# Retention decode in a hybrid decoder kernel: the first partial product of the query goes to SBUF instead of PSUM, and two PSUM banks take turns

## The chip, the cores and the metric

The kernel runs on one core of one Trainium2 chip. The metric is the device time of one execution in microseconds. Each time given is the median of three runs; the core has a tensor engine (TensorE, PE in the profile, PEld for its weight loads), a vector engine (VectorE, DVE), a scalar engine (ScalarE, ACT), GpSimd (POOL) and SyncE (SP). Each runs its own sequence of instructions in order, and they wait for one another on semaphores.

## The reference, cut to what matters

One inference step of four layers (retention, pooling, dilated attention, retention), each followed by a SwiGLU FFN, for a prompt of 256 positions and 8 samples of one position each. The change is in the retention layers, and there in the part of the samples. Per sample and head a state matrix S of 256 x 512 is read from HBM, updated, written back and read out by the query:

```python
def step(s, inp):
    qc, kc, vc = inp
    ...
    o = (jnp.einsum('bnhm,bmhv->bnhv', a, vc)
         + jnp.einsum('bnhk,bhkv->bnhv', qc, s) * xi[None, :, :, None])
    s = g_c[None, :, None, None] * s + jnp.einsum('bmhk,bmhv->bhkv', kc * zeta[None, :, :, None], vc)
    return s, o
...
o = (o - mu) * lax.rsqrt(var + GN_EPS)
o = o.reshape(B, L, hv) * jax.nn.silu(g.astype(jnp.float32))
return o.astype(xn.dtype) @ w_out, s
```

For one sample this is S' = gamma S + k v^T, and its output is q^T S', a row of 512 numbers. After that comes a group norm over each head's 512 outputs. There are 8 samples and 4 heads, so 32 states of 512 KB in each of the two retention layers.

## The kernel before

All matrix products run as sums of three products of rounded parts (high by high, high by low, low by high). A weight unit of 128 x 2048 numbers is loaded by SyncE into `raw` (3 buffers). ScalarE writes its high part (`hi`, line 419), GpSimd in the retention layers the low part (`lo`, line 1322), and TensorE multiplies (`proj`, lines 1418, 1419 for the high part, 1425 for the low one): 32 matmuls and then 16 of 264 columns. `hi` of unit u+3 waits until TensorE is through with unit u, and `lo` follows `hi`.

A retention layer has four heads of six units each (q, k, two of v, two of the gate), and then eight units of the output projection. The samples of head h-1 are worked off during the first four units of head h, two per unit, and those of the last head during the first units of the output projection. The samples have numbers n = 0 to 31 in a layer, and g counts on over both layers. Per state, by five engines:

- ScalarE loads it into one of five buffers `st` (`load_to`, line 499, which waits until the state that had the buffer is stored and read out, `t_ready`), and scales it by gamma (`scale_to`, line 507).
- TensorE spreads v of this sample over 128 partitions into PSUM bank 2 of `mix` (`spread`, line 1520). It waits until the update of the state before has read that bank.
- VectorE adds k v^T, two operations (`update`, line 992).
- ScalarE stores the state (`store`, line 524) and multiplies its upper half by q into PSUM bank 3 (`t_first`, line 518). It waits until VectorE is through with the bank, `t_ready` of the state before.
- VectorE multiplies the lower half and adds (`t_last`, line 1001), into `tq` in SBUF. It waits until TensorE has read `tq` of the state before, `qs_done`.
- TensorE sums over the partitions (`query`, line 1529), in a position two samples after the `spread` of this state.

TensorE's `spread` and `query` stand inside `proj`, after its first 16 matmuls and after 8 of its last 16 (`between`). When the last sample of a head is through, ScalarE copies its outputs (`sample_out`, line 530), VectorE begins the sums of the group norm (`gn_first`, line 1009, `gsq`), and TensorE finishes them in the fifth unit (`gn_mean`, line 1542). In that same unit TensorE turns v around into banks 1, 3 and 2 of `mix`, so these must be free. All of the order is written out by hand in the loops below, for each engine on its own.

## Time and profile before

| | |
|---|---|
| time, median of 3 (lowest to highest) | 2017.72 us (2015.72 to 2018.61) |
| profiled execution, its own time | 2017.72 us |
| its span, first to last instruction | 2015.9 us |
| mean granted TensorE clock | 0.94 |
| TensorE busy | 1848.3 us, 92% |
| VectorE busy | 1081.7 us, 54% |
| ScalarE busy | 910.9 us, 45% |
| GpSimd busy | 781.0 us, 39% |
| DMA | 172 GB/s on average |

Busy times are of each engine by itself, and they overlap. A share of the chain that ended last tells what the end of the program hung on: TensorE 76%, VectorE 11%, DMA 5%, ScalarE 5%. In a timeline row the bracket at the end says how long the engine stood idle before it and who released it. The two retention layers lie at about 30 to 333 us and 1484 to 1788 us.

### The profile page before, as it was taken

The numbers are of one execution on the slowest core, as the hardware profiler recorded it, in microseconds if no ns is written. First come the engines' busy times: TensorE is split into PE (matmuls) and PEld (weight loads), VectorE is DVE, ScalarE is ACT, GpSimd is POOL, SyncE is SP. The second block draws the span as 40 slices with busy tenths as digits, with TensorE's granted clock in tenths as the row PEclk, the third lists the DMA queues.
The fourth block names the chain that finished last, engine by engine and source line by source line (L and its number), as shares of the span: only waits on it lengthen the run. The fifth ranks groups of instructions, "written<-read, shape, count | busy, mean of one in ns | idle before, by whom it ended". The sixth has DMA issues, their size and how long they took to land.

```text
span 2015.9 us, 31964 instructions
## 1 busy us (share of the span) xinstructions
PE 1848.3 (92%) x13864; PEld 1775.1 (88%) x13864; DVE 1081.7 (54%) x1136; ACT 910.9 (45%) x1056; POOL 781.0 (39%) x228
## 2 busy tenths in 40 slices
PE   6998888999849999899999989899989989889998
PEld 6988878999738999898999979899989888789997
DVE  3355654675367763545454552676344556547653
ACT  4554555434334344444343433544455555454443
POOL 3544535445213553332122100345455445254452
PEclk9999989999968999899999976999999999899999
DMA  7757753455423556755445520354567567544552
GB/s 234 242 194 254 272 198 126 147 174 180 128 94 126 168 170 210 207 170 155 143 142 146 153 74 23 125 186 165 194 209 265 204 222 261 188 131 154 192 172 85
DMA packets 305761, 346.80 MB, mean 172 GB/s; under 512 B 7703, under 2 KB 269335, under 8 KB 305615
## 3 DMA queue, kind: packets, MB, share of 16 engines
q1 hardware_dynamic: 257696, 259.84, 40.3%
q10 hardware_dynamic: 47927, 84.93, 11.9%
q8 instruction: 110, 1.80, 0.4%
q14 instruction: 28, 0.23, 0.0%
HBM read 300.17 MB, written 44.82 MB: 171 GB/s over the span
## 4 chain that ended last, share of the span: by engine, by line
PE 76%; DVE 11%; DMA 5%; ACT 5%; issue 3%; ACTq 1%; DVEq 0%; PEldq 0%
PE acc L1418 19%; PE acc L1419 18%; PE acc L1425 18%; DMA out_dram<-st 2%; DMA st<-in_state_ret_dram 2%; PE acc L1446 2%; PE mix L1811 2%; ACT w_hi L419 2%; PE acc L1447 2%; PE mix L1480 1%; DVE gsq L1009 1%; PE acc L1452 1%; PE mix L1772 1%; PE mix L1744 1%; PE mix L1529 1%
## 5 line engine op out<-in xcount | busy, mean ns | idle before, releaser
L1322 POOL TENSOR_TENSOR w_lo<-raw,w_hi 128x2048 fp32r<-128x2048 f32 (+2 forms) x162 | 692.4, 4278 | 766.3 <-ACT w_hi L419 766.3
L1418 PE MATMUL acc<-g_hi,w_hi 128*128 128x264 f32 x2588 | 666.2, 293 | 24.2 <-DVE y L923 11.1
L1419 PE MATMUL acc<-g_lo,w_hi 128*128 128x264 f32 x2588 | 653.0, 288 | 0.0
L419 ACT ACTIVATE w_hi<-raw 128x2048 fp32r<-128x2048 f32 (+3 forms) x260 | 455.7, 1754 | 162.4 <-PE acc L1425 82.4
L879 DVE TENSOR_TENSOR w_lo<-raw,w_hi 128x2048 fp32r<-128x2048 f32 (+2 forms) x98 | 381.3, 3891 | 273.9 <-ACT w_hi L419 273.8
L1418 PEld LDWEIGHTS acc<-g_hi,w_hi 128*128 128x128 f32 x2588 | 496.6, 192 | 35.0 <-issue 24.9
L1419 PEld LDWEIGHTS acc<-g_lo,w_hi 128*128 128x128 f32 x2588 | 497.4, 192 | 1.2
L1425 PE MATMUL acc<-g_hi,w_lo 128*128 128x264 f32 x2588 | 355.6, 289 | 0.0
L1425 PEld LDWEIGHTS acc<-g_hi,w_lo 128*128 128x128 f32 x2588 | 336.7, 193 | 2.2
L1355 POOL TENSOR_TENSOR h_lo<-hid,h_hi 128x528 fp32r<-128x528 f32 x44 | 59.1, 1343 | 326.1 <-ACT h_hi L660 326.1
L1418 PE MATMUL acc<-h_hi,w_hi 128*128 128x264 f32 x664 | 164.1, 284 | 0.0
L1419 PE MATMUL acc<-h_lo,w_hi 128*128 128x264 f32 x664 | 164.1, 284 | 0.0
L657 ACT ACTIVATE silu_gate<-gate 128x528 f32<-128x528 f32 x44 | 28.4, 645 | 285.1 <-DVE gate L1122 285.1
L1418 PEld LDWEIGHTS acc<-h_hi,w_hi 128*128 128x128 f32 x664 | 125.1, 188 | 0.0
L1419 PEld LDWEIGHTS acc<-h_lo,w_hi 128*128 128x128 f32 x664 | 124.9, 188 | 0.0
L1446 PE MATMUL acc<-g_hi,w_hi 128*128 128x264 f32 x224 | 69.2, 331 | 30.9 <-DVE g_lo L891 30.9
L992 DVE SCALAR_TENSOR_TENSOR st<-mix,k_s,st 128x512 f32<-128x512 f32 x128 | 89.8, 744 | 2.8 <-PE mix L1520 2.8
L1001 DVE SCALAR_TENSOR_TENSOR tq<-st,rq,mix 128x512 f32<-128x512 f32 x64 | 47.8, 746 | 80.7 <-ACT mix L518 52.4
L1425 PE MATMUL acc<-h_hi,w_lo 128*128 128x264 f32 x664 | 90.9, 284 | 0.0
L1425 PEld LDWEIGHTS acc<-h_hi,w_lo 128*128 128x128 f32 x664 | 84.7, 188 | 0.1
L507 ACT ACTIVATE st<-st 128x1024 f32<-128x1024 f32 x64 | 67.0, 1050 | 33.5 <-DMA st<-in_state_ret_dram 21.0
L1446 PEld LDWEIGHTS acc<-g_hi,w_hi 128*128 128x128 f32 x224 | 50.5, 225 | 33.9 <-issue 33.6
(215 smaller groups left out, 2457.3 us busy)
## 6 DMA issues: line engine op xcount, KB each, us to landing
raw<-in_w_ffn_in_dram SPq DMA_DIRECT2D x88, 1024.0 KB, 5.3
raw<-in_w_in_ret_dram SPq DMA_DIRECT2D x48, 1024.0 KB, 6.0
raw<-in_w_in_attn_dram SPq DMA_DIRECT2D x36, 1024.0 KB, 5.4
st<-in_state_ret_dram ACTq DMA_DIRECT2D x64, 512.0 KB, 6.5
out_dram<-st ACTq DMA_DIRECT2D x64, 512.0 KB, 5.7
raw<-in_w_ffn_out_dram SPq DMA_DIRECT2D x32, 768.0 KB, 4.5
raw<-in_w_ffn_out_dram SPq DMA_DIRECT2D x32, 640.0 KB, 4.4
raw<-in_w_out_ret_dram SPq DMA_DIRECT2D x16, 1024.0 KB, 6.5
```

Source lines behind the costliest of these rows:

```text
L419: A(w_hi[:, u % SPL, 0:size[u]], raw[:, u % RAW, 0:size[u]], ACT.Copy).then_inc(hi_split, 1)
L507: A(st[:, g % ST], st[:, g % ST], ACT.Copy, scale=GAMMA[n // 8]).then_inc(st_scaled, 1)
L879: TT(w_lo[:, u % SPL, 0:size[u]], raw[:, u % RAW, 0:size[u]], w_hi[:, u % SPL, 0:size[u]].bitcast(F32), ALU.subtract).then_inc(lo_by_dve, 1)
L992: ins = STT(st[:, g % ST, kt, :], mix[:, 2, :], k_s[:, n // 8 % 2, kt, b:b + 1], st[:, g % ST, kt, :], ALU.mult, ALU.add)
L1001: STT(tq[:], st[:, g % ST, 1, :], rq[:, n // 8 % 2, 1, SEQ + b:SEQ + b + 1], mix[:, 3, :], ALU.mult, ALU.add).then_inc(t_ready, 1)
L1322: TT(w_lo[:, u % SPL, 0:size[u]], raw[:, u % RAW, 0:size[u]], w_hi[:, u % SPL, 0:size[u]].bitcast(F32), ALU.subtract).then_inc(lo_by_pool, 1)
L1355: TT(h_lo[:, 2 * j:2 * j + 2, :], hid[:, j % 2], h_hi[:, 2 * j:2 * j + 2, :].bitcast(F32), ALU.subtract).then_inc(h_lo_ready, 1)
L1418: MM(out, wh, x_hi[:, ks[k], :], start=first and k == 0, stop=False)
L1419: MM(out, wh, x_lo[:, ks[k], :], start=False, stop=False)
L1425: ins = MM(acc[:, 2 * (pair % 2) + t, 0:T], w_lo[:, u % SPL, o:o + P], x_hi[:, ks[k], :], start=False, stop=last and k == len(ks) - 1)
L1446: MM(out, wh, g_hi[:, k, :], start=(k == 0), stop=False)
L1447: MM(out, wh, g_lo[:, k, :], start=False, stop=False)
```

## The change

The upper half of the read-out, `t_first`, is written into `tq` in SBUF, and `t_last` adds the lower half to it in place. `t_first` therefore waits for `query` of the state before (`qs_done`) and `t_last` no longer does. The freed bank 3 takes turns with bank 2 for `spread`, which now waits for the update before the last one. Written in another order are: VectorE, with the next `update` ahead of the `t_last` of the state before; ScalarE, with `t_first` of a state behind the load and `hi` that follow it, and the scaling of two states together at the end of a unit; and in the last part the square and the root of the group norm.

```diff
@@ -511,11 +511,9 @@
                     g = 32 * r + n
                     act.wait_ge(st_updated, g + 1)
                     if g:
-                        act.wait_ge(t_ready, g)
+                        act.wait_ge(qs_done, g)
                     b = n % 8
-                    if b == 0:
-                        act.wait_ge(s1_ready, RH * r + n // 8 + 1)
-                    A(mix[:, 3, :], st[:, g % ST, 0, :], ACT.Copy, scale=rq[:, n // 8 % 2, 0, SEQ + b:SEQ + b + 1])\
+                    A(tq[:], st[:, g % ST, 0, :], ACT.Copy, scale=rq[:, n // 8 % 2, 0, SEQ + b:SEQ + b + 1])\
                         .then_inc(t_first_ready, 1)
 
                 def store(n):
@@ -562,11 +560,11 @@
                         if h or s:
                             hi(ub + s + 2)
                         if h:
-                            t_first(n)
+                            if s:
+                                t_first(n - 1)
                             store(n)
                             load_to(n + 5)
-                            scale_to(n + 3)
-                            t_first(n + 1)
+                            t_first(n)
                             store(n + 1)
                             scale_to(n + 4)
                         if s == 3:
@@ -578,6 +576,8 @@
                             A(kz[:], mix[:, 1, :].rearrange("p (c k) -> p c k", c=2), ACT.Copy,
                               scale=zeta[:, h:h + 1]).then_inc(kz_ready, 1)
 
+                    if h:
+                        t_first(8 * h - 1)
                     hi(ub + 6)
                     if h:
                         sample_out(gh - 1, 1 - par)
@@ -620,14 +620,16 @@
                         hi(uo + 2)
                     if b == 5:
                         hi(uo + 3)
-                    t_first(n)
+                    if b:
+                        t_first(n - 1)
+                    if b == 3:
+                        gn_square(3)
+                    if b == 6:
+                        gn_sqrt(3)
                     store(n)
-                    if b == 2:
-                        gn_square(3)
-                    if b == 5:
-                        gn_sqrt(3)
                     load_to(n + 4)
                     scale_to(n + 3)
+                t_first(31)
                 ro_split(3)
                 sample_out(gh, 1)
                 gn_square(3, True)
@@ -989,16 +991,14 @@
                     dve.wait_ge(vb_done, g + 1)
                     dve.wait_ge(st_scaled, g + 1)
                     for kt in range(2):
-                        ins = STT(st[:, g % ST, kt, :], mix[:, 2, :], k_s[:, n // 8 % 2, kt, b:b + 1],
+                        ins = STT(st[:, g % ST, kt, :], mix[:, 2 + g % 2, :], k_s[:, n // 8 % 2, kt, b:b + 1],
                                   st[:, g % ST, kt, :], ALU.mult, ALU.add)
                     ins.then_inc(st_updated, 1)
 
                 def t_last(n):
                     g, b = 32 * r + n, n % 8
                     dve.wait_ge(t_first_ready, g + 1)
-                    if g:
-                        dve.wait_ge(qs_done, g)
-                    STT(tq[:], st[:, g % ST, 1, :], rq[:, n // 8 % 2, 1, SEQ + b:SEQ + b + 1], mix[:, 3, :],
+                    STT(tq[:], st[:, g % ST, 1, :], rq[:, n // 8 % 2, 1, SEQ + b:SEQ + b + 1], tq[:],
                         ALU.mult, ALU.add).then_inc(t_ready, 1)
 
                 def gn_first(h, late=False):
@@ -1043,11 +1043,11 @@
                     for s in range(4):
                         if h:
                             n = 8 * (h - 1) + 2 * s
+                            update(n)
                             if s:
                                 t_last(n - 1)
-                            update(n)
+                            update(n + 1)
                             t_last(n)
-                            update(n + 1)
                         evac(s)
                         if s == 1:
                             dve.wait_ge(acc_read, pb + 2)
@@ -1080,23 +1080,23 @@
                         gn_last(h - 1)
                 gn_first(3)
                 update(24)
+                update(25)
                 t_last(24)
-                update(25)
+                gn_center(3)
+                update(26)
                 t_last(25)
-                update(26)
-                gn_center(3)
-                t_last(26)
                 update(27)
                 gn_second(3)
+                t_last(26)
+                update(28)
                 t_last(27)
-                update(28)
+                update(29)
                 t_last(28)
-                update(29)
-                t_last(29)
                 update(30)
                 gn_inverse(3)
+                t_last(29)
+                update(31)
                 t_last(30)
-                update(31)
                 gn_last(3)
                 t_last(31)
                 gn_first(3, True)
@@ -1515,9 +1515,9 @@
                         pe.wait_ge(sel_ready, r + 1)
                         pe.wait_ge(v_stack_ready, gh + 1)
                         pe.wait_ge(s1_ready, gh + 1)
-                    if g:
-                        pe.wait_ge(st_updated, g)
-                    MM(mix[:, 2, :], sel[:, b:b + 1].broadcast_to([P, P]), v_stack[:],
+                    if g > 1:
+                        pe.wait_ge(st_updated, g - 1)
+                    MM(mix[:, 2 + g % 2, :], sel[:, b:b + 1].broadcast_to([P, P]), v_stack[:],
                        start=True, stop=True).then_inc(vb_done, 1)
 
                 def query(n):
@@ -1591,7 +1591,6 @@
                             pe.wait_ge(kz_ready, gh + 1)
                             if h:
                                 pe.wait_ge(st_updated, 32 * r + 8 * h)
-                                pe.wait_ge(t_ready, 32 * r + 8 * h)
                             for j, bank in enumerate((1, 3)):
                                 for t in range(2):
                                     for c in range(2):
```

The names in the rows that follow: `st` is the state, `tq` the read-out, `mix` PSUM, `rq` the query, `k_s` the key, `w_hi` the high part of a weight unit, `rk` and `rv` what becomes key and value. VectorE in the first two units of the second head, before. Line 992 is `update`, line 1001 `t_last`:

```order
L992 SCALAR_TENSOR_TENSOR st<-mix,k_s,st 128x512 x2
L1001 SCALAR_TENSOR_TENSOR tq<-st,rq,mix 128x512
L992 SCALAR_TENSOR_TENSOR st<-mix,k_s,st 128x512 x2
L1041 TENSOR_TENSOR rq<-acc,rstd_pre 128x528
L1001 SCALAR_TENSOR_TENSOR tq<-st,rq,mix 128x512
L992 SCALAR_TENSOR_TENSOR st<-mix,k_s,st 128x512 x2
L1001 SCALAR_TENSOR_TENSOR tq<-st,rq,mix 128x512
L992 SCALAR_TENSOR_TENSOR st<-mix,k_s,st 128x512 x2
L1041 TENSOR_TENSOR rk<-acc,rstd_pre 128x528
```

And the same place in the changed kernel, where `update` is line 994 and `t_last` line 1001:

```order
L994 SCALAR_TENSOR_TENSOR st<-mix,k_s,st 128x512 x4
L1001 SCALAR_TENSOR_TENSOR tq<-st,rq,tq 128x512
L1041 TENSOR_TENSOR rq<-acc,rstd_pre 128x528
L994 SCALAR_TENSOR_TENSOR st<-mix,k_s,st 128x512 x2
L1001 SCALAR_TENSOR_TENSOR tq<-st,rq,tq 128x512
L994 SCALAR_TENSOR_TENSOR st<-mix,k_s,st 128x512 x2
L1001 SCALAR_TENSOR_TENSOR tq<-st,rq,tq 128x512
L1041 TENSOR_TENSOR rk<-acc,rstd_pre 128x528
```

Two updates now stand together ahead of the first `t_last`, and each later `t_last` has moved one `update` back. Its second tensor is `tq` in SBUF instead of `mix` in PSUM.

ScalarE in the second unit of a head and the beginning of the third, before, with what each row waits for. Line 499 is the load, 419 `hi`, 518 `t_first`, 524 the store, 507 the scaling:

```order
L499 DMA st<-in_state_ret_dram 128x2x512 [waits t_ready,st_stored3]
L419 ACTIVATE w_hi<-raw 128x2048 [waits unit_done,raw_landed0]
L518 ACTIVATE mix<-st,rq 128x512 [waits t_ready,st_updated]
L524 DMA out_dram<-st 128x2x512 [waits st_updated]
L499 DMA st<-in_state_ret_dram 128x2x512 [waits t_ready,st_stored4]
L507 ACTIVATE st<-st 128x1024 [waits st_landed2]
L518 ACTIVATE mix<-st,rq 128x512 [waits t_ready,st_updated]
L524 DMA out_dram<-st 128x2x512 [waits st_updated]
L507 ACTIVATE st<-st 128x1024 [waits st_landed3]
```

And in the changed kernel, where `t_first` is line 516 and the store 522:

```order
L499 DMA st<-in_state_ret_dram 128x2x512 [waits t_ready,st_stored3]
L419 ACTIVATE w_hi<-raw 128x2048 [waits unit_done,raw_landed0]
L516 ACTIVATE tq<-st,rq 128x512 [waits qs_done,st_updated]
L522 DMA out_dram<-st 128x2x512 [waits st_updated]
L499 DMA st<-in_state_ret_dram 128x2x512 [waits t_ready,st_stored4]
L516 ACTIVATE tq<-st,rq 128x512 [waits qs_done,st_updated]
L522 DMA out_dram<-st 128x2x512 [waits st_updated]
L507 ACTIVATE st<-st 128x1024 [waits st_landed2]
L507 ACTIVATE st<-st 128x1024 [waits st_landed3]
```

The rows look much alike, but the first `t_first` behind `hi` is now that of the sample before the unit's first one, and the second that of the unit's first; the one of the unit's second sample has gone behind the next unit's `hi`. Both wait for `qs_done`, and the load ahead of them for `t_ready` as before.

## Rows read from the trace of the kernel before

**Rows 1.** Windows: busy us (instructions) of PE, PEld, DVE, ACT, POOL, granted clock, DMA share, GB/s.

```profile
137.00:202.00 65.00, 58.89 (x434) 54.90 (x433) 36.38 (x42) 34.84 (x37) 29.94 (x7) 0.95 0.68 235
182.00:183.00 1.00, 1.00 (x6) 0.90 (x5) 0.43 (x1) 0.00 (x0) 0.00 (x0) 0.50 1.08 383
```

**Rows 2.** Waits of TensorE from 137 to 202 us: total, times, longest.

```profile
PE mix L1542 <- DVE gsq L1009: 5.0, 1, 5.0
PE mix L1529 <- DVE tq L1001: 0.4, 1, 0.4
```

**Rows 3.** Waits of TensorE from 267 to 335 us.

```profile
PE mix L1529 <- DVE tq L1001: 5.0, 1, 5.0
PE mix L1520 <- DVE st L992: 1.4, 2, 1.1
```

**Rows 4.** Three source lines: duration in ns, shortest/median/longest, first and last start.

```profile
L1001 DVE SCALAR_TENSOR_TENSOR tq<-st,rq,mix x64: 731/748/749, 78.8 to 1754.2; 128x512 f32<-128x512 f32 x64
...
L992 DVE SCALAR_TENSOR_TENSOR st<-mix,k_s,st x128: 736/744/751, 76.3 to 1751.1; 128x512 f32<-128x512 f32 x128
...
L1059 DVE TENSOR_TENSOR q_xi<-rq,tret x8: 418/1748/3932, 46.9 to 1680.3; 128x256 f32<-128x256 f32 x8
```

**Rows 5.** VectorE in order of time: start, length, line, operation.

```profile
143.36 0.75 DVE L1001 SCALAR_TENSOR_TENSOR tq<-st,rq,mix 128x512 f32<-128x512 f32 x1 [3.16 <-ACT mix L518]
...
158.83 0.75 DVE L1001 SCALAR_TENSOR_TENSOR tq<-st,rq,mix 128x512 f32<-128x512 f32 x1 [2.94 <-ACT mix L518]
...
161.43 1.75 DVE L1059 TENSOR_TENSOR q_xi<-rq,tret 128x256 f32<-128x256 f32 x1
...
167.68 0.75 DVE L1001 SCALAR_TENSOR_TENSOR tq<-st,rq,mix 128x512 f32<-128x512 f32 x1 [2.19 <-ACT mix L518]
...
175.34 4.95 DVE L1009 TENSOR_TENSOR gsq<-y 128x528 f32<-128x528 f32 x1 [4.09 <-ACT y L530]
...
293.14 1.75 DVE L1025 RECIPROCAL grstd<-std 128x256 f32<-128x256 f32 x1
```

**Rows 6.** GpSimd in order of time.

```profile
142.83 4.57 POOL L1322 TENSOR_TENSOR w_lo<-raw,w_hi 128x2048 fp32r<-128x2048 f32 x1 [0.26 <-ACT w_hi L419]
...
158.30 4.60 POOL L1322 TENSOR_TENSOR w_lo<-raw,w_hi 128x2048 fp32r<-128x2048 f32 x1 [4.68 <-ACT w_hi L419]
...
175.23 4.49 POOL L1322 TENSOR_TENSOR w_lo<-raw,w_hi 128x2048 fp32r<-128x2048 f32 x1 [3.49 <-ACT w_hi L419]
...
273.10 4.59 POOL L1322 TENSOR_TENSOR w_lo<-raw,w_hi 128x2048 fp32r<-128x2048 f32 x1 [0.89 <-ACT w_hi L419]
```

**Rows 7.** ScalarE in order of time, ACTq its own queue.

```profile
140.85 1.90 ACT L419 ACTIVATE w_hi<-raw 128x2048 fp32r<-128x2048 f32 x1
142.66 0.67 ACT L518 ACTIVATE mix<-st,rq 128x512 f32<-128x512 f32 x1
...
173.25 1.90 ACT L419 ACTIVATE w_hi<-raw 128x2048 fp32r<-128x2048 f32 x1
...
271.13 1.90 ACT L419 ACTIVATE w_hi<-raw 128x2048 fp32r<-128x2048 f32 x1
...
277.35 0.39 ACTq L499 DMA_DIRECT2D st<-in_state_ret_dram  x1
...
281.70 1.06 ACT L507 ACTIVATE st<-st 128x1024 f32<-128x1024 f32 x1 [1.75 <-DMA st<-in_state_ret_dram]
...
287.69 1.06 ACT L507 ACTIVATE st<-st 128x1024 f32<-128x1024 f32 x1 [4.35 <-DMA st<-in_state_ret_dram]
...
291.14 1.28 ACT L541 ACT_TABLE_LOAD   x1
```

**Rows 8.** TensorE in order of time.

```profile
180.43 2.10 PE L1542 MATMUL mix<-gsq,tbase 128*128 128x264 f32 x4 [5.01 <-DVE gsq L1009]
...
272.69 0.95 PE L1529 MATMUL mix<-tbase,tq 128*128 128x1 f32 x8
...
300.37 1.18 PE L1529 MATMUL mix<-tbase,tq 128*128 128x1 f32 x8
```

## The prediction

> **What bounds the kernel now.** I read the page first, then the stretches by stage, then what TensorE waited for inside them, then the four engines' own sequences in order of time. TensorE is busy 92% of the span, so only the stages where it stands still matter, and of those the change touches the two retention layers (about 30 to 333 us and 1484 to 1788 us). There a head of the layer takes 65 us, with TensorE 58.9 us busy in one of them and the core's DMA engines 0.68 busy [rows 1]. What it waits for in such a head is not the per-sample chain that the change works on. The reader is to see in [rows 2] that the sums of the group norm cost 5.0 us and the wait for `t_last` 0.4 us. Only in the last part of the layer, where eight samples are spread over the output projection, does that chain cost 5.0 us, and the wait of `spread` for `update` 1.4 us [rows 3]. Over two layers the waits that the change aims at are worth about 2 x (3 x 0.4 + 6.4) = 15 us at the very most, and 2 x (1.2 + 1.4) = 5 if the long one stays, since behind it stands a landing DMA (287.69 in [rows 7]).
>
> **The forms of `t_last` and what GpSimd does to VectorE.** `t_last` and `update` now each read one tensor from SBUF and one from PSUM. Their 64 and 128 instances last 731 to 749 ns and 736 to 751 ns [rows 4], so none was ever held up. That is so although 42 of the 64 `t_last` start inside one of GpSimd's `w_lo` operations, as the one at 158.83 does inside 158.30 to 162.90 [rows 5, 6]. A neighbour of theirs is different: `q_xi`, with both tensors in SBUF, starts at 161.43 in that same operation and ends at 163.18, 0.28 us after GpSimd, for work that takes 0.42 us at its shortest [rows 4].  `gsq` at 175.34 ends 0.57 us after GpSimd's 179.72 and took 4.95 us. So a VectorE operation with both operands in SBUF that starts under a GpSimd `w_lo` waits until GpSimd has finished.
>
> **What the change adds.** `t_first` writes `tq` instead of PSUM bank 3, and `t_last` then reads `st` and `tq`: both in SBUF. The trace has no SCALAR_TENSOR_TENSOR of that kind under a `w_lo`, so its price has two ends. Low end: 0.75 us as now. High end: the rest of a 4.6 us GpSimd operation and about 0.6 us after it, the way of `gsq` and `q_xi`. I take the high end, since every two-operand SBUF operation that met a `w_lo` went that way, and since I see no reason why the multiplier in front should change how the second tensor is fetched. The Trainium skill, "SBUF — State Buffer", section "Who interferes with whom", says that any VectorE instruction with two SBUF inputs contends with a GpSimd instruction that reads SBUF, whichever kind it is, and that the loser is blocked fully; by that rule the high end holds, by the letter of the rows alone it is shown for TENSOR_TENSOR.
>
> The new order makes them meet. ScalarE's order in a unit is now load, `hi`, `t_first(n-1)`; GpSimd starts its `w_lo` 0.1 us after the `hi` that it needs (140.85 + 1.90 = 142.75, 142.83) and `t_last` can start 0.7 us after it (ScalarE's `t_first` at 142.66, `t_last` at 143.36) [rows 5 to 7]. GpSimd is always first by 0.5 us. `t_last(n-1)` of each unit then ends 0.1 + 4.6 + 0.6 = 5.3 us after the end of `hi`. The output of ScalarE going to SBUF I cost at nothing: between 0.1 us less and 0.1 us more than its 0.67 by the spread of ScalarE's 512-column work, and it lies ahead of a wait for GpSimd that swallows it. The Trainium skill, "ScalarE: Activation LUTs", calls PSUM the faster destination of an ACTIVATE; that would add a little to `t_first`, which the sum leaves out.
>
> **One unit in steady state.** A load waits for the `t_last` of the state that held its buffer, and that is the last `t_last` of the unit before; the rest follows from it. Load issue 0.4, `hi` 1.9, GpSimd 0.1 + 4.6, end of `t_last(n-1)` 0.6, start of `query` 0.1 and its length 0.8, `spread` to the start of `update` 0.45, `update` 1.4, `t_last(n)` 0.7: 11.0 us per unit. Now the starts of the even `t_last` run from 143.36 to 167.68 in three units, 8.1 us each [rows 5]. At 11.0 us a unit the DMA engines have 3 MB per 11 us instead of per 8, so I take stores and loads as hidden (1 MB of weights and two states in and out are 3 MB a unit; with 0.68 busy over the head [rows 1] there is room).
>
> **One head.** In the second head with samples (137 to 202 us): the first `t_last` is ready at 143.38, GpSimd runs until 147.40, it ends at 148.0 instead of 144.1, +3.9. Three units at 11.0 instead of 8.1 add 8.8: the fourth even `t_last` ends at 181.1 instead of 168.4. Then the head closes on its group norm. `query` 0.9, the last `t_first` 0.7, which now stands ahead of `hi`, and `hi` 1.9 end at 184.65; now that `hi` ends at 173.25 + 1.90 = 175.15 [rows 7]. From its end to TensorE's sums are 5.28 us (180.43, [rows 8]), `gsq` held by GpSimd included, before and after. So the sums start at 189.9 instead of 180.4: +9.5. The 5.0 us in which TensorE stood are the cover that swallows 3 of the 12.7. The first head with samples gives +9.8 in the same way, the third +9.6. Sum of three: 28.9.
>
> **The last part.** `hi` (271.13 now, 270.55 when `t_first` no longer stands before it) is followed by GpSimd's 4.6 us (now 273.10 [rows 6]), so the first `t_last` ends near 277.7 and its `query` starts at 277.8 instead of 272.69 [rows 8]: +5.1. Here three states follow at about 3.6 us each (`query` 0.8, 0.45, `update` 1.4, `t_last` 0.7, waits), so that the fourth `update` ends near 283.9, and behind it on ScalarE stands the load of the state that holds things up. It needs some 5 us (one issued at 277.35 had landed at 281.70 [rows 7]), is scaled, then comes `hi` to 291.9, and the fifth `t_last` again meets GpSimd and ends at 297.2. The sixth waits for `t_first`, table load and square root (2.0 from the load to the reciprocal) and reciprocal (1.75) [rows 5, 7]: its `query` at 303.2, the next at 306.6, the last at 309.8 instead of 300.37 [rows 8]: +9.4. What TensorE no longer waits for (`spread`, 1.4) is inside that. The square root moves behind a later `t_first` and is inside it too.
>
> **TensorE's clock.** After the 5.0 us gap the granted clock is 0.50, that is 1.2 GHz [rows 1], and the four matmuls of the sum at 180.43 take 2.10 us [rows 8]. Half-speed stretches will now fall into several smaller gaps. Because the unit is set by ScalarE, VectorE and GpSimd, with TensorE waiting 2 to 4 us in it, most of that is hidden; I take 0, with -2 to +2 us per head as bounds.
>
> **Sum.** 28.9 + 9.4 = 38.3 us per layer, 76.6 for two. The profiled execution took 2017.72 us (span 2015.9), which is also the median of the three. 2017.7 + 76.6 = 2094.3, say 2094.
>
> **Rivals.**
> (a) SCALAR_TENSOR_TENSOR isn't held by GpSimd. For it: no row shows this kind held. Then only the order counts. In the heads, `t_first(n-1)` behind load and `hi` comes up to 2 us late, while the stores leave some 1 to 3 us earlier by the same walk through the sequences; both sit in the shadow of the 5 us and nearly cancel (-2 to +2 per layer). In the last part the fifth `t_first`, not the sixth, stands behind the landing at 287.69 and the `hi` after it [rows 7], so both `query` there wait: +5 per layer. 2017.7 + 2 x 4 = 2026; range 2012 to 2040.
> (b) It helps: not held, and TensorE's waits go as intended. Place: the last part, where the 5.0 us for `t_last` [rows 3] shrinks with the load issued earlier, and the DMA chain in the heads ends up to 1.5 us sooner. Price: 2 x (3 x 1.5 + 1.4) = 12 us gained, 2006. It decides only if a landing moves more than the 5 us by which the fifth `t_first` is late. Against it: in the last part a store can leave earlier by no more than the 1.4 us for which `spread` waits [rows 3].
> (c) Held, but the waits overlap more than I think, as when loads or `hi` don't queue behind a held `t_last`: only the first block per unit counts beyond the TensorE work, some 1.5 us per unit instead of 2.9, 2 x (3 x 5.5 + 6) = 45, 2063.
> (d) Held and worse: the half clock of several gaps adds 2 us per head and per last part, 16 in all: 2110.
>
> **Chances.** Forecast as summed 0.58, (c) 0.15, (d) 0.12, (a) 0.11, (b) 0.04. The likeliest alone spans 2075 to 2108. Taking in (d) and most of (c), and leaving out (a) and (b), the range is 2052 to 2115. With 0.2% (4 us) as what a measurement tells from no change: slower 0.94, same 0.02, faster 0.04.
>
> **What would show it.** In the changed profile: `t_last` with a mean well over 0.75 us, those after a `hi` at 4.5 to 5.0 us and ending 0.6 us after a GpSimd `w_lo`, some 28 of 64; TensorE waiting for `t_last` 2 to 6 us several times in each head; the wait for `gsq` at about 2 us instead of 5; DMA share in the heads near 0.6; `update` still at 0.74 us. If the longest `t_last` is 0.75 us, the main step is wrong and (a) is true. If they are held and the time is under 2050, the chain per unit is wrong.

## The result, and the profile after

| | before | after |
|---|---|---|
| time, median of 4 runs (lowest to highest) | 2018.16 us (2015.72 to 2021.13) | 2130.24 us (2122.43 to 2138.32) |
| ratio to before | | 1.0555, 95% interval 1.0505 to 1.0604 |
| span of the profiled execution | 2015.9 us | 2133.8 us |
| mean granted clock | 0.940 | 0.915 |

The change costs 112 us. The direction was forecast, the size was not: 2094 was said, and 2130 lies outside 2052 to 2115.

The page of the profile after, its busy times and the two rows of its chain that ended last:

```profile
PE 1907.2 (89%) x13864; PEld 1826.4 (86%) x13864; DVE 1153.4 (54%) x1136; ACT 912.3 (43%) x1056; POOL 780.1 (37%) x228
...
PE 75%; DVE 16%; ACT 4%; issue 3%; ACTq 1%; DMA 1%; DVEq 0%; PEldq 0%
PE acc L1418 18%; PE acc L1419 17%; PE acc L1425 17%; DVE tq L1001 5%; PE mix L1529 3%; DVE st L994 2%; PE mix L1810 2%; PE acc L1446 2%; PE acc L1447 1%; PE mix L1480 1%; PE acc L1452 1%; DVE gsq L1009 1%; PE mix L1771 1%; ACT w_hi L419 1%; PE mix L1743 1%
```

No engine has more instructions than before. VectorE's share of the chain went from 11 to 16%, and `t_last` (`tq`, line 1001) alone holds 5% of it, while the DMA's share fell from 5% to 1%. TensorE is busy for 59 us more with as many matmuls: more of them ran at the low clock (0.915 granted on average, 0.940 before).

The line of `t_last` after, duration in ns as shortest/median/longest, the row that answers to the first of [rows 4]:

```profile
L1001 DVE SCALAR_TENSOR_TENSOR tq<-st,rq,tq x64: 740/752/4524, 79.9 to 1871.6; 128x512 f32<-128x512 f32 x64
```

The median has not moved (748 before, 752 now). 28 of the 64 last longer than 1 us, the longest 4.52, and above 0.75 us each they sum to 86 us.

Windows of after over its second head with samples and over the last part, with the columns of [rows 1]:

```profile
147.40:226.60 79.20, 64.97 (x432) 60.18 (x432) 46.94 (x41) 35.00 (x38) 29.88 (x7) 0.89 0.57 193
305.00:370.30 65.30, 49.41 (x258) 47.09 (x259) 35.62 (x41) 25.29 (x29) 15.54 (x5) 0.69 0.37 129
```

The head took 65 us at a clock of 0.95 and a DMA share of 0.68; now it is 79 us at 0.89 and 0.57. In the last part the clock is 0.69. What TensorE waited for, first in the second head (136 to 213 us, answering to [rows 2]), then in the last part (290 to 375 us, to [rows 3]):

```profile
PE mix L1529 <- DVE tq L1001: 11.4, 6, 4.2
PE mix L1542 <- DVE gsq L1009: 2.2, 1, 2.2
...
PE mix L1529 <- DVE tq L1001: 14.8, 5, 6.7
```

The one wait for `gsq` fell from 5.0 to 2.2 us, and six waits for `t_last` took its place. In the last part 5.0 us became 14.8; the waits of `spread` (line 1520) are gone, as the change intends, and were worth 1.4.

All the difference lies in the two retention layers. The cuts are VectorE's last step on the prompt's state in each head (`S`, line 1078 in both kernels), 2.6 to 4.2 us ahead of the first sample's `update`, and at the end its first copy of the output projection. So cut they take, in us:

| | head 1 | head 2 | head 3 | last part | layer |
|---|---|---|---|---|---|
| before, first layer | 61.5 | 65.1 | 64.6 | 45.5 | 236.7 |
| before, second layer | 61.5 | 65.3 | 64.4 | 48.8 | 240.0 |
| after, first layer | 74.7 | 79.2 | 78.4 | 65.3 | 297.6 |
| after, second layer | 76.2 | 78.4 | 78.3 | 65.3 | 298.3 |

That is 60.9 and 58.3 us, 119.2 together, where the spans differ by 117.9 and 76.6 was predicted.

### The profile page after: what moved, and what is told of

Same layout as the page of the kernel before. It is cut to its first block, busy times and chain, and to the rows that moved or that the text cites. A ratio compares the mean times of both kernels' runs of the same rounds, so it can differ in the third digit from the quotient of the medians.

```text
span 2133.8 us, 31896 instructions
## 1 busy us (share of the span) xinstructions
PE 1907.2 (89%) x13864; PEld 1826.4 (86%) x13864; DVE 1153.4 (54%) x1136; ACT 912.3 (43%) x1056; POOL 780.1 (37%) x228
## 4 chain that ended last, share of the span: by engine, by line
PE 75%; DVE 16%; ACT 4%; issue 3%; ACTq 1%; DMA 1%; DVEq 0%; PEldq 0%
PE acc L1418 18%; PE acc L1419 17%; PE acc L1425 17%; DVE tq L1001 5%; PE mix L1529 3%; DVE st L994 2%; PE mix L1810 2%; PE acc L1446 2%; PE acc L1447 1%; PE mix L1480 1%; PE acc L1452 1%; DVE gsq L1009 1%; PE mix L1771 1%; ACT w_hi L419 1%; PE mix L1743 1%
## 5 line engine op out<-in xcount | busy, mean ns | idle before, releaser
L1418 PE MATMUL acc<-g_hi,w_hi 128*128 128x264 f32 x2588 | 681.0, 297 | 25.1 <-DVE y L925 11.0
L1419 PE MATMUL acc<-g_lo,w_hi 128*128 128x264 f32 x2588 | 666.8, 293 | 0.0
L1418 PEld LDWEIGHTS acc<-g_hi,w_hi 128*128 128x128 f32 x2588 | 509.5, 197 | 35.7 <-issue 24.8
L1419 PEld LDWEIGHTS acc<-g_lo,w_hi 128*128 128x128 f32 x2588 | 509.4, 197 | 1.4
L1425 PE MATMUL acc<-g_hi,w_lo 128*128 128x264 f32 x2588 | 361.4, 292 | 0.0
L1425 PEld LDWEIGHTS acc<-g_hi,w_lo 128*128 128x128 f32 x2588 | 343.2, 196 | 2.5
L1355 POOL TENSOR_TENSOR h_lo<-hid,h_hi 128x528 fp32r<-128x528 f32 x44 | 58.6, 1333 | 324.5 <-ACT h_hi L662 324.5
L1529 PEld LDWEIGHTS mix<-tbase,tq 128*128 128x128 f32 x512 | 80.2, 238 | 98.7 <-DVE tq L1001 64.8
L1529 PE MATMUL mix<-tbase,tq 128*128 128x1 f32 x512 | 82.6, 282 | 88.4 <-DVE tq L1001 88.4
L1001 DVE SCALAR_TENSOR_TENSOR tq<-st,rq,tq 128x512 f32<-128x512 f32 x64 | 133.9, 2092 | 24.9 <-ACT tq L516 24.8
L516 ACT ACTIVATE tq<-st,rq 128x512 f32<-128x512 f32 x64 | 45.9, 718 | 147.2 <-PE mix L1529 147.2
L1446 PE MATMUL acc<-g_hi,w_hi 128*128 128x264 f32 x224 | 67.3, 325 | 30.9 <-DVE g_lo L893 30.9
```

What stands on the lines that cost most here:

```text
L516: A(tq[:], st[:, g % ST, 0, :], ACT.Copy, scale=rq[:, n // 8 % 2, 0, SEQ + b:SEQ + b + 1])\
L1001: STT(tq[:], st[:, g % ST, 1, :], rq[:, n // 8 % 2, 1, SEQ + b:SEQ + b + 1], tq[:], ALU.mult, ALU.add).then_inc(t_ready, 1)
L1355: TT(h_lo[:, 2 * j:2 * j + 2, :], hid[:, j % 2], h_hi[:, 2 * j:2 * j + 2, :].bitcast(F32), ALU.subtract).then_inc(h_lo_ready, 1)
L1418: MM(out, wh, x_hi[:, ks[k], :], start=first and k == 0, stop=False)
L1419: MM(out, wh, x_lo[:, ks[k], :], start=False, stop=False)
L1425: ins = MM(acc[:, 2 * (pair % 2) + t, 0:T], w_lo[:, u % SPL, o:o + P], x_hi[:, ks[k], :], start=False, stop=last and k == len(ks) - 1)
```

## Where the unit's time goes

This is the chain of after through one unit of the second head: start, length, engine and line, in order of time.

```profile
164.22 3.64 DVE tq L1001
167.86 0.04 issue
167.91 1.05 PE mix L1529 x8
168.96 0.35 PE mix L1520
169.31 0.03 issue
169.33 1.42 DVE st L994 x2
170.75 0.02 issue
170.78 0.38 ACTq L522
...
171.20 0.25 ACT st L507
...
171.49 0.39 ACTq L499
...
172.17 0.89 ACT st L507
173.06 0.06 issue
173.11 1.90 ACT w_hi L419
...
175.20 0.43 ACT tq L516
175.63 0.02 issue
175.66 4.51 DVE tq L1001
180.17 0.04 issue
180.21 1.87 PE mix L1529 x8
```

And the GpSimd operations that belong to it:

```profile
162.72 4.58 POOL L1322 TENSOR_TENSOR w_lo<-raw,w_hi 128x2048 fp32r<-128x2048 f32 x1 [3.11 <-ACT w_hi L419]
175.09 4.52 POOL L1322 TENSOR_TENSOR w_lo<-raw,w_hi 128x2048 fp32r<-128x2048 f32 x1 [7.79 <-ACT w_hi L419]
188.52 4.58 POOL L1322 TENSOR_TENSOR w_lo<-raw,w_hi 128x2048 fp32r<-128x2048 f32 x1 [8.91 <-ACT w_hi L419]
```

`t_last` starts at 164.14 under the `w_lo` that ends at 167.30, and ends 0.55 us after it. All 28 held ones end 0.54 or 0.55 us after theirs. Then `query`, `spread`, `update`, and on ScalarE store, scaling, load, scaling, `hi`, and with that the next `w_lo`. The period is 175.09 - 162.72 = 12.37 us, the next one 13.43. The prediction walked the same chain and came to 11.0. From the end of `update` (170.74) to the start of `hi` (173.11) it had 0.7 for `t_last(n)` and 0.4 for the load, 1.1 us; the trace has 2.37. In it stand the two `scale_to` (1.06 and 1.04 us, line 507), which in the changed order stand behind the store of the unit's second state and ahead of the next unit's load and `hi`. The rows of the order that stand ahead of the prediction show them there; its sum left them out. In the 13.43 us unit the granted clock is 0.50 from 180.2 to 182.7, against 1.00 from 167.9 to 169.3: the `query` at 180.21 takes 1.87 us instead of 1.05, and the `spread` behind it 0.64 instead of 0.35. That is the 1.1 us by which this unit is longer. In the third head of this layer the same `query` runs at full clock, 1.05 us, and the unit takes 12.35.

The last part, `query` on TensorE in order of time, after:

```profile
318.29 1.84 PE L1529 MATMUL mix<-tbase,tq 128*128 128x1 f32 x8 [6.69 <-DVE tq L1001]
322.93 1.86 PE L1529 MATMUL mix<-tbase,tq 128*128 128x1 f32 x8 [0.40 <-DVE tq L1001]
...
341.56 1.87 PE L1529 MATMUL mix<-tbase,tq 128*128 128x1 f32 x8 [4.46 <-DVE tq L1001]
348.66 1.87 PE L1529 MATMUL mix<-tbase,tq 128*128 128x1 f32 x8 [2.84 <-DVE tq L1001]
353.33 1.86 PE L1529 MATMUL mix<-tbase,tq 128*128 128x1 f32 x8 [0.40 <-DVE tq L1001]
357.84 1.70 PE L1529 MATMUL mix<-tbase,tq 128*128 128x1 f32 x8
```

In the changed form `t_first` waits for the `query` before it (`qs_done`), `t_last` for `t_first`, and the next `query` for `t_last`. The clock is low behind these gaps (6.69 us ahead of the first row, and the `query` then takes 1.84 us at a granted clock of 0.50), and the slower `query` stands on the chain itself.

## Experiments

Two theories after the result. **H**: nearly all of the loss is `t_last` being held by GpSimd; the order alone costs little. Its rival: the new order costs by itself, through `t_first` behind load and `hi`. Inside H, what was missing in the sum: the scalings (**S**), the clock, or both with additive shares (**A**). Each of the runs had three rounds beside the kernel before, which came to 2016.34, 2015.61 and 2013.36 us on the chips used.

**The new order, the old form.** `t_first` writes PSUM again, and all else keeps the changed order. With it come back single banks and their waits.

```diff
-                    A(tq[:], st[:, g % ST, 0, :], ACT.Copy, ...)
+                    A(mix[:, 3, :], st[:, g % ST, 0, :], ACT.Copy, ...)
...
-                    STT(tq[:], st[:, g % ST, 1, :], rq[...], tq[:], ...)
+                    STT(tq[:], st[:, g % ST, 1, :], rq[...], mix[:, 3, :], ...)
```

> The changed kernel with the changed order kept, but t_first again in PSUM bank 3, t_last reading PSUM, spread in bank 2 alone and the old waits. Theory H (the 112 us come from t_last being held by GpSimd, because both its tensors are in SBUF): no t_last over 0.8 us, time 2015 to 2045. Theory O (the new order alone is what costs, since each t_first stands behind load and hi): above 2090 with every t_last at 0.75 us.

Measured: 2023.22 us, ratio 1.0047 (1.0015 to 1.0079). The longest `t_last` is 0.75 us:

```profile
L1005 DVE SCALAR_TENSOR_TENSOR tq<-st,rq,mix x64: 736/746/749, 79.8 to 1761.6; 128x512 f32<-128x512 f32 x64
```

The layers take 242.6 and 243.5 us, 9.4 more than before in the two together. The loss lies where rival (a) put it: the heads differ by -3.3 to +2.6 us, the last part by +7.0 and +7.2. So the order by itself costs about 9 us in the traces and 7 by the medians, and of the 119 the form in that order costs about 110. The second bank for `spread` is inside these 110: no run has it alone.

**The change whole, GpSimd's operation in four pieces.**

```diff
+                for i in range(parts):
+                    a, b = i * step, (i + 1) * step
+                    ins = TT(w_lo[:, u % SPL, a:b], raw[:, u % RAW, a:b],
+                             w_hi[:, u % SPL, a:b].bitcast(F32), ALU.subtract)
+                ins.then_inc(lo_by_pool, 1)
```

> The changed kernel, with each w_lo of GpSimd in the retention layers written as four operations of a quarter of the columns. Theory H (VectorE waits for the GpSimd operation under way, and for that only): the longest t_last falls from 4.52 to about 1.9 us, the same 28 are touched, and the time falls to 2040 to 2060. Theory K (VectorE waits until GpSimd has nothing more queued, or is slowed for as long as GpSimd works): t_last stays at 3 to 4.5 us and the time at 2115 or more.

Measured: 2023.72 us, ratio 1.0044 (1.0013 to 1.0075), lower than theory H's own 2040. `t_last` in this run:

```profile
L1001 DVE SCALAR_TENSOR_TENSOR tq<-st,rq,tq x64: 741/1271/1859, 80.2 to 1761.3; 128x512 f32<-128x512 f32 x64
```

46 of them now last over 1 us, but none over 1.86, and the excess falls from 86 to 25.5 us. VectorE is thus let in between two GpSimd instructions: 44 of the 46 end 0.55 us after the piece under which they began. The other two (1.85 and 1.86 us) began less than 0.1 us before the end of a piece and waited through the next one too. The same work is done in the same order, and some 105 us come back. It is the holds that cost them, but not those of `t_last` alone, for the pieces shorten `gsq` too, first in the change and then in this run:

```profile
L1009 DVE TENSOR_TENSOR gsq<-y x10: 176/3965/4781, 126.4 to 1875.4; 128x528 f32<-128x528 f32 x6, 128x512 f32<-128x512 f32 x2, 128x16 f32<-128x16 f32 x2
...
L1009 DVE TENSOR_TENSOR gsq<-y x10: 174/1494/1531, 114.2 to 1765.1; 128x528 f32<-128x528 f32 x6, 128x512 f32<-128x512 f32 x2, 128x16 f32<-128x16 f32 x2
```

Over the six heads with samples that is 18 us less, 9.0 instead of 27.0. No run splits the gain between the two, and it is a likely reason, not a shown one, why the time fell below 2040. The last parts stay 11.5 and 8.8 us longer than before, and five of the six heads come out shorter than before. GpSimd is held in its turn: where another piece follows, in 31 of the 46 cases, it lasts 1.7 us instead of 1.3.

**The form in the old order.** The kernel before, with only `t_first` into `tq`.

```diff
-                        act.wait_ge(t_ready, g)
+                        act.wait_ge(qs_done, g)
...
-                    A(mix[:, 3, :], st[:, g % ST, 0, :], ACT.Copy, ...)
+                    A(tq[:], st[:, g % ST, 0, :], ACT.Copy, ...)
```

> The kernel before, in its own order and with one bank for spread, but with t_first written to tq in SBUF, waiting for qs_done, and t_last reading it there. Theory H (the form is what costs, whatever the order): t_last up to 4.5 us wherever it meets a w_lo, time above 2080. Theory I (only form and new order together cost, since the new order puts t_last right behind hi): few t_last held, under 2045.

Measured: 2069.43 us, ratio 1.0270 (1.0223 to 1.0318), between the ranges of the two theories and so in neither. 30 `t_last` are held, for 79 us in all, almost as much as in the change, and yet the loss is half. GpSimd there, second head with samples:

```profile
161.77 4.58 POOL L1318 TENSOR_TENSOR w_lo<-raw,w_hi 128x2048 fp32r<-128x2048 f32 x1 [6.18 <-ACT w_hi L419]
171.81 4.58 POOL L1318 TENSOR_TENSOR w_lo<-raw,w_hi 128x2048 fp32r<-128x2048 f32 x1 [5.46 <-ACT w_hi L419]
181.86 4.54 POOL L1318 TENSOR_TENSOR w_lo<-raw,w_hi 128x2048 fp32r<-128x2048 f32 x1 [5.46 <-ACT w_hi L419]
```

The period is 10.05 us instead of 12.37. In the old order the held `t_last` is the one of the unit's first state; its `query` stands behind the `spread` that the next `update` needs. In the changed order it is the one of the state before, whose `query` stands ahead of that `spread`: so `update` starts 1.5 us after the held one's end (167.85 to 169.33 above) where it follows at once in the old order (176.95, 176.87), and from its end to `hi` are 2.4 us instead of 1.6, with two scalings there and not one. That is the 2.3 us.

**One scaling position.** The change, with the scaling of the two states ahead of `t_first(n)` and `store(n+1)`, where ScalarE has to wait for `query`.

```diff
                             load_to(n + 5)
+                            scale_to(n + 4)
                             t_first(n)
                             store(n + 1)
-                            scale_to(n + 4)
```

> The changed kernel, with the scaling of the two states put ahead of t_first(n) in each unit of the heads instead of behind the second store. Theory S (the two scalings, 2.0 us on ScalarE between the last t_last of a unit and the next hi, are a term that the prediction left out): units of 12.4 us become 11.1, over 6 heads with three such units each 6 x 3 x 1.3 = 23 us, time near 2107. Theory C (only TensorE's half clock was left out): no change, 2125 to 2135.

Measured: 2116.92 us, ratio 1.0501 (1.0447 to 1.0555). The layers take 288.2 and 287.9 us, so 9.4 and 10.4 less than the change, 3.3 per head; the last part, which the edit leaves alone, stays at 65.4. This is theory S in kind, but not in size: 23 us were said, and it is 20 by the traces and 13 by the medians. The first steady unit takes 11.6 us and not 11.1, for ScalarE does not wait long enough there to hide both scalings. Some of the 3.3 is not theirs, since `gsq` is held for less too in four of the six heads (2.8 to 3.2 us instead of 4.8).

**The clock kept up.** The change, with matmuls of no use in TensorE's gaps ahead of some `query`, into the bank that the following `spread` overwrites.

```diff
+                def fill(n, count):
+                    ...
+                    for _ in range(count):
+                        MM(mix[:, 2 + g % 2, 0:256], ident, tbase[:, 0:256], start=True, stop=True)
...
+                    if n < 24:
+                        fill(n, {2: 4, 3: 5, 5: 5, 7: 4}.get(n % 8, 0))
+                    else:
+                        fill(n, {26: 10, 30: 6, 31: 5}.get(n, 0))
```

> The changed kernel, with idle matmuls (fp32, 128x256, result never used) ahead of the queries that wait for a held t_last: 4 or 5 in a head's units, 10, 6 and 5 in the last part, so that TensorE stands still for less than 3 us at a time. Theory C (the half clock after the gaps lies on the chain, because query and spread sit between one t_last and the next): granted clock in the retention layers near 1.0 and 35 to 50 us gained, about 2085. Theory N (the half clock is hidden as forecast): clock up, time the same within 5 us or longer.

Measured: 2112.14 us, ratio 1.0504 (1.0443 to 1.0565). The same two windows as above, at this run's second head and last part, and four `query` of the last part:

```profile
149.30:227.50 78.20, 68.39 (x468) 62.58 (x468) 49.50 (x42) 35.01 (x38) 29.82 (x7) 0.96 0.57 195
306.30:365.40 59.10, 50.89 (x300) 46.88 (x301) 36.03 (x41) 25.38 (x29) 15.57 (x5) 0.86 0.41 143
...
319.58 1.02 PE L1529 MATMUL mix<-tbase,tq 128*128 128x1 f32 x8 [2.39 <-DVE tq L1001]
...
340.29 1.05 PE L1529 MATMUL mix<-tbase,tq 128*128 128x1 f32 x8 [2.50 <-DVE tq L1001]
346.58 1.05 PE L1529 MATMUL mix<-tbase,tq 128*128 128x1 f32 x8 [0.15 <-DVE tq L1001]
350.13 1.05 PE L1529 MATMUL mix<-tbase,tq 128*128 128x1 f32 x8 [1.19 <-DVE tq L1001]
```

The clock in the head is back at 0.96, and the six heads are as long as ever, 465.1 us together against 465.2. On the whole nothing is gained there: what is gained before a `t_last` is lost again, since it starts earlier under the same `w_lo` and is held longer (101 us of excess instead of 86). A half-clock `query` behind a held `t_last` is not hidden: the second head, which had the unit of 13.43 us, is 1.0 us shorter, and its units take 12.46 and 12.32. The first head is 1.0 us longer, for which no run gives a cause. In the last part six of the eight `query` take 0.95 to 1.05 us where seven took 1.70 to 1.87, and it shrinks from 65.3 to 59.1 and 59.9 us. Neither theory holds in full; the layers say 12 us in all.

**Both.** The two edits together.

> The changed kernel with both earlier edits: scaling ahead of t_first(n), and idle matmuls ahead of the queries that wait for a held t_last. Alone they brought a retention layer from 298 to 288 and 292 us. Theory A (two terms on the same chain that add up, and with them the walk of the prediction is whole): 282 us per layer or a little less, granted clock as before the change, time near 2100; the prediction had 238 + 38 = 277 for a layer. Theory B (one hides the other): 288 us per layer, no better than the scaling alone.

Measured: 2100.53 us, ratio 1.0429 (1.0386 to 1.0473); layers 282.3 and 281.8 us, 15.9 less than the change. The sum of the two single ones is 9.9 + 5.9 = 15.8. The terms add. But the scalings are not off the chain even here. ScalarE in the second head of this run, behind a `t_last` held until 167.54:

```profile
168.06 2.01 ACT L507 ACTIVATE st<-st 128x1024 f32<-128x1024 f32 x2 [5.08 <-DVE tq L1001]
169.97 0.70 ACT L516 ACTIVATE tq<-st,rq 128x512 f32<-128x512 f32 x1
...
172.04 1.91 ACT L419 ACTIVATE w_hi<-raw 128x2048 fp32r<-128x2048 f32 x1 [1.36 <-DVE tq L1001]
```

Both scalings now stand ahead of `t_first(n)`, and `t_last(n)`, the load and `hi` follow it. From 167.54 to 172.04 are 4.50 us, where the prediction's walk had 3.85 for this stretch, and the unit takes 11.6 us.

**Away from the change: what stops `gsq`.** The cover under which the prediction put 3 us per head was the 5.0 us wait for `gsq` in the kernel before. It is itself such a hold: `gsq` has both its operands in SBUF and meets the `w_lo` that follows the seventh `hi` ([rows 5, 6]). So the kernel before, with the sample's outputs copied ahead of that `hi`.

```diff
-                    hi(ub + 6)
                     if h:
                         sample_out(gh - 1, 1 - par)
+                    hi(ub + 6)
+                    if h:
                         load_to(8 * h + 4)
```

> The kernel before, with sample_out put ahead of hi(ub+6) on ScalarE, so that gsq starts before GpSimd does. Theory G (gsq is held for 4.3 us by the w_lo that follows this hi, the same mechanism as in t_last): gsq takes 0.7 us instead of 4.95, TensorE's 3 to 5 us wait for it in six heads goes, with the half clock after it; 6 x 5 = 30 us or more gained, 1975 to 1990. Theory D (stores and loads then decide): under 10 us gained.

Measured: 1980.74 us, ratio 0.9838 (0.9792 to 0.9885), better than both kernels. VectorE's row of `gsq` and GpSimd's behind it in this run, second head with samples:

```profile
167.98 0.71 DVE L1010 TENSOR_TENSOR gsq<-y 128x528 f32<-128x528 f32 x1 [3.27 <-ACT y L530]
...
169.76 4.61 POOL L1323 TENSOR_TENSOR w_lo<-raw,w_hi 128x2048 fp32r<-128x2048 f32 x1 [4.56 <-ACT w_hi L419]
```

0.71 us instead of 4.95: it starts 1.8 us ahead of the `w_lo` instead of 0.1 behind it. TensorE's wait of 5.0 us for it is gone. The second `gsq` (line 1021) is held in this head instead, for 2.52 us, with a wait of 0.9. The heads take 56.5, 58.6 and 57.5 us, 5 to 7 less than before, for two exchanged instructions.

**The same, with `w_lo` in four pieces.** The edits of the split and the exchange together, on the kernel before.

> As the swap of sample_out and hi in the kernel before, and w_lo of the retention layers in four pieces on GpSimd. Theory G: q_xi and the copy of k are held for less too, but they are off the chain, so the same as the swap within 4 us. Rival: the pieces cost GpSimd time and lengthen its chain, 5 us or more slower than the swap alone.

Measured: 1976.99 us, ratio 0.9817 (0.9778 to 0.9856). The layers are 220.1 and 219.6 us against 219.8 and 220.5: no difference that can be told. What is still held after the exchange (`q_xi` in the second head takes 1.74 us with the whole `w_lo`, as before, and 0.93 with the pieces) costs nothing measurable.

**The exchange, and ScalarE's order in the last part.**

```diff
-                    if b == 5:
-                        hi(uo + 3)
                     t_first(n)
...
-                    scale_to(n + 3)
+                    if b != 4:
+                        scale_to(n + 3)
+                    if b == 5:
+                        hi(uo + 3)
```

> The swapped version (sample outputs copied ahead of the seventh hi) plus one more move, in the last part of a retention layer: the scaling of the state that is read latest is no longer in front of the sixth t_first, and the hi of the fourth output unit stands behind that t_first, the square root and the load instead of ahead of them. Theory L (the 5.0 us in which TensorE waits for t_last in the last part hang on the landing of a state and the hi behind it, since both stand in front of t_first on ScalarE): t_first no longer waits for either, the 5.0 us shrink to 1 or 2, the last part goes from 47.1 to 42 to 44 us, and the time from 1980.7 to 1968 to 1976. Theory N (the hi is needed by TensorE just as soon, or the later update needs the scaled state anyway): the wait only moves to another row, the last part stays at 46 to 49 us and the time at 1978 to 1986.

Measured: 1978.47 us, ratio 0.9835 (0.9806 to 0.9863); last parts 47.9 and 49.5 us against 47.1 and 48.3. TensorE's waits in the last part of this run:

```profile
PE mix L1522 <- DVE st L994: 3.8, 3, 2.4
PE mix L1531 <- DVE tq L1003: 3.1, 2, 1.6
```

The 5.0 us for `t_last` have become 3.1, and 2.4 more stand at `spread` (3.8 instead of 1.4), since the `update` that it waits for needs the state that was scaled late. Theory N: the wait only changed its row. The moved `hi` also makes a new hold: `y<-y,grstd` (line 1032), with both tensors in SBUF, starts under the `w_lo` behind it and takes 3.04 us instead of 1.22.

## Why the prediction missed, step by step

- **`t_last` is held by GpSimd**: right. 28 of 64 were forecast as held, and 28 are; they end 0.55 us after the `w_lo`, where 0.6 was said. Not all are as long as was said: 11 take 4.5 us, within the 4.5 to 5.0 forecast, and 17 take 2.7 to 4.2, since they start 0.9 to 2.5 us into the `w_lo` and not 0.5. The end is the same, and the chain goes by the end. The Trainium skill, "SBUF — State Buffer", section "Who interferes with whom", has every VectorE instruction with two SBUF inputs contend with a GpSimd one that reads SBUF, with the later one blocked for the whole of the other. The trace agrees for SCALAR_TENSOR_TENSOR (4.52 us), and the run in four pieces agrees for "the whole of the other": with pieces the longest is 1.86.
- **One unit in steady state, 11.0 us**: this term of the sum was mis-sized, and it is the step that failed first. It measures 12.37 us, and 13.43 in the unit with a half-clock `query`. Missing were the two scalings, 1.3 us, which the walk put at nothing without naming them. The remaining 0.1 us is what small differences leave, a full-clock `query` of 1.05 us where 0.8 was taken among them. The first two steps of the walk held: with the 12.25 us by which this head starts later in the trace of after, the first even `t_last` of the second head was to end at 160.25 and did at 160.16, the second was due at 171.35 and came at 171.40; the next ones, due at 182.35 and 193.4, came at 184.83 and 197.2. Up to the second the scalings fall where ScalarE waits anyway.
- **One head, +9.5 to +9.8 us**: measured +13.2, +14.1, +13.8 in the first layer and +14.7, +13.1, +13.9 in the second. Moving the scalings brings back 3.3 per head.
- **The last part, +9.4**: measured +19.8 and +16.5. The two holds came as forecast (4.48 and 4.50 us); between them the states took 4.7 to 5.7 us each, from `t_first` to `t_first`, instead of 3.6. The landing of a state that was put ahead of the fifth `t_last` is not on the chain: the scaling at 333.50 follows the store and the load's issue at once, and what they wait for is the `update` at 331.12, whose `spread` stood behind sixteen matmuls that took 0.22 us each at half clock.
- **TensorE's clock, 0**: over the heads as a whole it came out so, within the bounds of 2 us per head, but in two of the six heads a half-clock `query` behind a held `t_last` made one unit 1.1 us longer. In the last part it is wrong: there the clock costs 5.8 us per part by the run with the filled gaps. There five of the eight `query` start as their `t_last` ends, and the next `t_first` waits for them, so their length counts in full; the reason given, that TensorE waits anyway, does not reach it. It does not fit the prediction's own walk either, which has `query` and `spread` on the chain of a unit.
- **DMA hidden**: right; share 0.57 in the second head, 0.6 forecast. `update` stayed at 0.75 us.
- **`t_first` into SBUF, 0**: it takes 0.72 us on average instead of 0.68, inside the 0.1 us allowed.
- **Rival (a), order alone 2026**: not what happened, but its price was sound, for the order alone measures 2023. **Rival (d)**, 2110, had the mechanism of the clock, but spread it over the heads too, where filling the gaps gains nothing on the whole.

The account per layer, means of the two: predicted 38.3, measured 59.6. Of the 21.3 missing, moving the scalings takes away 9.9 and filling the gaps 5.9, nearly all of it in the last part. 5.5 are left: in the kernel with both edits the heads of the first layer are 2.8 us and its last part 4.5 us longer than the prediction's, in the second 2.3 and 1.2. In the heads the scalings have a part in this too, as the rows of that run show, some 0.6 us in each of the first two steady units. That `gsq` is held for less there (2.9 to 3.1 us instead of 4.8 in five of the six heads) hides some of the rest. What is left in the last part stays open.

## What to carry to other kernels

An operand that moves from PSUM to SBUF can turn a VectorE instruction that GpSimd never holds into one that waits for it, so look first at which GpSimd operations run when it starts. Where such a hold lies on the chain, cut the GpSimd operation in pieces (some 105 us here, with the shorter `gsq` in it) or bring the VectorE instruction ahead of it (1.6% of the kernel before, for two exchanged instructions). When a period is worked out, walk each engine's order row by row between two waits, every instruction counted: two scalings left out were the largest part of this miss that a run shows.

## What the runs showed of the hardware that was not expected

Cutting `w_lo` in four costs nothing that the time shows (1976.99 against 1980.74 us), although GpSimd is then busy with it for 721 us instead of 693; in the changed kernel more `t_last` meet a piece (46) than met a whole `w_lo` (28). A longer sum of holds isn't a longer kernel: 79 us of holds go with a loss of 54 us in one order and 86 us with 110 in the other, and with the gaps filled 101 us of holds stand in a kernel whose two layers are 12 us shorter. And restoring the clock in a head ahead of a held instruction gives nothing on the whole, since the holder's end sets the time: the heads of the first layer took 75.7 to 78.8 us at a clock of 0.94 to 0.96, and 74.7 to 79.2 at 0.86 to 0.89.
